# Moving the broadcast of the RMSNorm roots between two weight units, and VectorE's scaling between two weight splits

## The chip, the cores and the metric

One Trainium2 chip, all 8 cores, each running the same program on its own share of the tokens and its own copy of the weights' stream. The metric is the device time in microseconds of the slowest core. The engines of a core are TensorE (PE in the profile, its weight loads PEld), VectorE (DVE), ScalarE (ACT), GpSimd (POOL) and SyncE (SP); each works through its own queue of instructions in order, and semaphores tie the queues together.

## The reference

One layer of a hybrid backbone with 2048 latent and 128 context tokens, width 1024, everything in fp32. Cut to what matters here:

```python
h = rmsnorm(x, norm_g) * (1 + scale[:, None]) + shift[:, None]      # shift, scale, gate from c @ w_ada
q, k, v, o, z_a, g_if, u, v_b, z_b, g_a, g_b = split_cols(h @ w_in)
h_a, Cn, nn_, mn = mlstm_bidir(q * DH_A ** -0.5, k, v, if_pre, C0, n0, m0, n_chunks)
y_a = sigmoid(o) * h_a * silu(z_a)
y_b = u * spatial_gate(v_b, g_sgu, w_s, b_s, n_chunks) * silu(z_b)
merged = sigmoid(g_a) * (y_a @ w_proj_a) + sigmoid(g_b) * (y_b @ w_proj_b)
out = x + gate[:, None] * (merged @ w_out)                            # then one last rmsnorm
```

The scan state of the mLSTM needs keys, values and gates of all tokens, so every core normalises and modulates all of them; everything else it computes for its own tokens alone.

## The kernel before

**Tokens.** A core owns 2 of the 16 latent chunks of 128 tokens and 16 context tokens (272 columns, tile `hown`). The other 14 latent chunks are its remote tokens (tile `hrem`). The tokens are normalised in 17 units: 0 to 2 are own and context tokens, 3 to 16 the remote chunks, one each.

**Steps.** The program goes through a list of steps: 4 of modulation weights (0 to 3), then projections of the own tokens with 256 output columns each: q (4 to 7), o and z in turn (8 to 15), u and zb in turn (16 to 23), ga (24 to 27), gb (28 to 31). The kv steps from 32 on read the remote tokens. A projection step reads two weight units of 128 x 1024 fp32 from a ring of five slots. fp32 products are made from fp32r parts: ScalarE rounds a weight unit to `whi` (`split` at L580), VectorE subtracts to get the rest `wlo` (`split` at L1101), and TensorE multiplies three of the four pairs. So a step has 2 units of 24 matmuls (L828) into one of two PSUM blocks. `split` for a step's weights is called in the step before it.

**A unit's way.** For unit u the tables `SUMS_AT`, `ROOTS_AT`, `SCALED_AT` and `MODULATED_AT` fix the steps s, s+1, s+2, s+2, with s = 4 + (u-3)*7//5 for the remote ones. Their scales fall into steps 6, 7, 8, 10, 11, 13, 14, 15, 17, 18, 20, 21, 22 and 24.

- GpSimd squares and adds up over the 8 feature tiles (`tree`, L453 and L456) once unit u has landed; the load goes into one of three buffers `xt` and is issued by ScalarE (`load_x`, L584) once unit u-3 is scaled.
- TensorE sums over the partitions at the end of step s (`sum_squares`, L846), into the PSUM bank that unit u-2 used. It waits until that unit is scaled.
- VectorE takes the mean in step s+1 (`mean_square`, L1108), GpSimd raises it to -0.5 (`power`, L468; for most units behind the tree of u+1), VectorE writes it on a diagonal between the two weight splits (`diagonal`, L1118), and TensorE spreads it over all partitions with two matmuls by ones at the end of the same step (`spread`, L854).
- VectorE scales the raw tokens in step s+2, ahead of its weight splits (`scale`, L1125). ScalarE, after its own two weight splits, modulates with 8 instructions (L597) and rounds to fp32r (L603). VectorE subtracts one step later (`low`, L1154). TensorE computes the gates of four chunks at a time (L872, 16 matmuls of 512 columns), and turns them (L882).

**Queue order of one step i in 6 to 24.** TensorE: products of both weight units, `sum_squares` due at i, `spread` due at i, gates. VectorE: evacuation of step i-1 (z: after ScalarE's sigmoid, L1180 and L1181), mean, `scale`, gate rows, split, `diagonal`, split, `low`. ScalarE: evacuation of step i-1 (L612), two splits, wait for `scale`, load of u+3, modulation, rounding, store of the stage. SP streams the weights as slots come free.

Of the kernel before, what the change touches and what calls it, by code (L numbers as in the profile page):

```python
# [1 line left out]

# [119 lines left out]
def build(nc):  # L135
# [33 lines left out]
    with top:  # L169
# [170 lines left out]
        def unit_width(u):  # L340
            return UW if u == 0 else P
# [18 lines left out]
        def token_tiles(u):  # L360
            return [(0, P), (P, UW)] if u == 0 else [(0, P)]

        def norm_bank(u):

            return side[0] if u % 2 else side[2]
# [5 lines left out]
        ROOTS_AT, SCALED_AT, MODULATED_AT, GATES_AT = ({s: [] for s in range(-1, len(STEPS))} for _ in range(4))  # L371
        STEP_OF = []
        for u in range(NU):
            s = u + 1 if u < 3 else 4 + (u - 3) * 7 // 5
# [22 lines left out]
        def slot_of(n):  # L397
            return n % RING
# [22 lines left out]
        with nc.Block() as block:  # L421
# [321 lines left out]
            def _(pe):  # L743
# [15 lines left out]
                def full(inst, b):  # L759
                    inst.then_inc(side_full[b], 1)  # L760

                def block_products(s):
                    b = blk[s.p]
                    if s.i >= 2:
                        pe.wait_ge(*block_read(STEPS[s.i - 2]))
                    if s.kind in ("mod", "gate"):
                        if s.i == 0:
                            pe.wait_ge(c_split, 1)
                        for uu, n in enumerate(s.units):
                            pe.wait_ge(w_split, n + 1)  # L770
                            for k in range(2):
                                K = 2 * uu + k
                                at = C0 + 4 * K
                                for r in (1, 0):
                                    last = nc.tensor.matmul(b[:, 0, :], few[:, at:at + P], wring[r][:, slot_of(n), k * 512:(k + 1) * 512],  # L775
                                                            start=(K == 0 and r == 1), stop=(K == KT - 1 and r == 0))
                            last.then_inc(w_used, 1)
                    elif s.kind == "kv":
                        if s.j == 0:
                            pe.wait_ge(h_ready, 3 + 2 * s.g + 2)  # L780
                        for uu, n in enumerate(s.units):
                            if s.g == 0:
                                pe.wait_ge(w_split, n + 1)
                            for c in range(2):
                                for k in range(2):
                                    K = 2 * uu + k
                                    for q, (l, r) in enumerate(PASSES):
                                        last = nc.tensor.matmul(b[:, c, :], hrem[l][:, 2 * s.g + c, K, :],  # L788
                                                                wring[r][:, slot_of(n), k * 512:(k + 1) * 512],
                                                                start=(K == 0 and q == 0), stop=(K == KT - 1 and q == 2))  # L790
                            if s.g == GROUPS - 1 and uu < 3:
                                last.then_inc(w_used, 1)
                        last.then_inc(w_used if s.g == GROUPS - 1 else kv_done, 1)
                    elif s.kind in ("v", "vb"):

                        for c in range(OWNC + 1):
                            lo = CTXO + c * P
                            out = b[:, c // 2, (c % 2) * DH:(c % 2 + 1) * DH]
                            for uu, n in enumerate(s.units):
                                pe.wait_ge(w_split, n + 1)  # L800
                                for k in range(4):
                                    K = 4 * uu + k
                                    for q, (l, r) in enumerate(PASSES):
                                        last = nc.tensor.matmul(out, hown[l][:, K, lo:lo + P], wring[r][:, slot_of(n), k * DH:(k + 1) * DH],  # L804
                                                                start=(K == 0 and q == 0), stop=(K == KT - 1 and q == 2))
                                if c == OWNC:
                                    last.then_inc(w_used, 1)
                    else:

                        src, lo, hi = {"kT": (hown, CTXO, HO), "pb": ((ybhi, yblo), 0, TOK), "pa": ((yahi, yalo), 0, TOK),  # L810
                                       "out": ((mghi, mglo), 0, TOK)}.get(s.kind, (hown, 0, TOK))
                        if s.kind == "q" and s.j == 0:
                            pe.wait_ge(first_ready, 1)
                        elif s.kind == "pb" and s.j == 0:
                            pe.wait_ge(yb_made, 1)
                        for uu, n in enumerate(s.units):
                            pe.wait_ge(w_split, n + 1)
                            if s.kind == "q" and s.j == 0 and uu == 1:
                                pe.wait_ge(h_ready, 2)
                            for f in range(2):  # L820
                                for k in range(4):
                                    K = 4 * uu + k
                                    if s.kind == "pa" and s.j == 0 and f == 0 and K in [lo for lo, _ in YA_TILES]:
                                        pe.wait_ge(ya_made, [lo for lo, _ in YA_TILES].index(K) + 1)
                                    if s.kind == "out" and s.j == 0 and f == 0 and K % 2 == 0:
                                        pe.wait_ge(mg_made, K // 2 + 1)
                                    for q, (l, r) in enumerate(PASSES):
                                        last = nc.tensor.matmul(b[:, f, 0:hi - lo], wring[l][:, slot_of(n), k * DH + f * P:k * DH + (f + 1) * P],  # L828
                                                                src[r][:, K, lo:hi], start=(K == 0 and q == 0), stop=(K == KT - 1 and q == 2))
                            last.then_inc(w_used, 1)  # L830
# [19 lines left out]
                def spread(u):  # L850

                    pe.wait_ge(diag_done, u + 1)
                    for lo, hi in token_tiles(u):
                        last = nc.tensor.matmul(norm_bank(u)[:, P + lo:P + hi], ones[0:hi - lo, :], rdiag[0:hi - lo, u % 2, lo:hi],  # L854
                                                start=True, stop=True)
                    last.then_inc(bcast_done, 1)
# [142 lines left out]
                for s in STEPS:  # L999
                    i = s.i  # L1000
# [6 lines left out]
                        sum_squares(2)  # L1007
                    if i in (2, 3):
                        turn_rows(i - 2)
                    block_products(s)  # L1010
                    if i == 3:
                        turn_rows(2)
                    for u in SUMS_AT[i]:
                        if u != 2:
                            sum_squares(u)
                    for u in ROOTS_AT[i]:
                        spread(u)
                    for n in GATES_AT[i - 1] if i else []:
                        turn_gates(n)
                    for n in GATES_AT[i]:  # L1020
# [57 lines left out]
            def _(dve):  # L1078
# [33 lines left out]
                def diagonal(u):  # L1112
                    dve.wait_ge(pow_done, u + 1)
                    if u >= 2:
                        dve.wait_ge(bcast_done, u - 1)
                    for t, (lo, hi) in enumerate(token_tiles(u)):
                        w = hi - lo
                        last = nc.vector.tensor_scalar(rdiag[0:w, u % 2, lo:hi], ident[0:w, 0:w], rcol[0:w, u % 2, t:t + 1], None, ALU.mult)  # L1118
                    last.then_inc(diag_done, 1)

                def scale(u):

                    w = unit_width(u)
                    dve.wait_ge(bcast_done, u + 1)
                    nc.vector.tensor_tensor(h_raw(1, u), raw_x(u), norm_bank(u)[:, P:P + w].unsqueeze(1).broadcast_to([P, KT, w]),  # L1125
                                            ALU.mult).then_inc(xhat_done, 1)
# [382 lines left out]
                for s in STEPS:  # L1509
                    i = s.i  # L1510
# [18 lines left out]
                        mean_square(u)  # L1529
                    if i != 4:  # L1530
                        for u in SCALED_AT[i]:
                            scale(u)
                    for n in GATES_AT[i - 1] if i else []:
                        w = GROUPED[n][1] * P
                        dve.wait_ge(rows_full, n + 1)
# [30 lines left out]
                    for k, n in enumerate(next_units(s) if i != 3 else []):  # L1566
                        split(n)
                        if k == 0:
                            for u in ROOTS_AT[i]:
                                diagonal(u)  # L1570
                    if i == FIRST["kv"]:
                        chain_slots()
                    for u in MODULATED_AT[i - 1] if i > 5 else []:
# [131 lines left out]
```

## Time and profile before

| | us |
|---|---|
| median of 3 runs | 877.41 (877.07 to 883.3) |
| profiled execution, slowest core's device time | 878.4 |
| its span (first to last instruction, core 5) | 876.8 |
| spans of the 8 cores | 867.8 to 876.8 |
| granted TensorE clock, mean of the cores | 0.970 to 0.979 |
| busy: PE 822.9, DVE 459.1, ACT 304.2, POOL 150.6 | 94%, 52%, 35%, 17% |

Times in the profile are microseconds from the start of the span; durations of groups are means in nanoseconds. "idle before <- X" is the time in which an engine stood still ahead of an instruction, with what it waited for. A granted clock of 1.00 is 2.4 GHz, and a mean below that is a stretch with part of it at 1.2 GHz. A chain of work is followed back from the last instruction to what released each step of it.

### The profile page before, as it was taken

How to read it: one execution, taken by the hardware profiler on the slowest of the kernel's cores; microseconds unless marked ns; L12 is line 12 of the kernel's file. 1: busy time of each engine (PE TensorE's matmuls, PEld its weight loads, DVE VectorE, ACT ScalarE, POOL GpSimd, SP SyncE). 2: the span in 40 equal slices, each digit the busy share in tenths (PEclk: the TensorE clock that was granted, in tenths of full speed). 3: DMA queues.
4: the chain of work that ended last, by engine and by line, in shares of the span. 5: the costliest groups of instructions: out<-in, count | busy, mean ns of one | idle time of the engine just before them, and what ended most of it. 6: DMA issues, size and time to landing. Idle time of an engine off the chain costs nothing.

```text
span 876.8 us, 13492 instructions; the slowest of 8 cores (867.8 to 876.8 us)
## 1 busy us (share of the span) xinstructions
PE 822.9 (94%) x5018; PEld 746.5 (85%) x5018; DVE 459.1 (52%) x721; ACT 304.2 (35%) x492; POOL 150.6 (17%) x132
## 2 busy tenths in 40 slices
PE   4729989999999999999999999999999999999995
PEld 2529989899999888888888888888999999988994
DVE  3896987888553222322332233223433467668773
ACT  4445685658444111211120112111335232334330
POOL 0675855673000000000000000000010000000011
PEclk9669999999999999999999999999999999999997
DMA  8846675656566000210031002000485533345851
GB/s 247 246 157 190 211 235 158 191 169 217 164 194 213 0 1 1 96 49 1 1 96 48 1 14 84 25 1 24 145 268 182 197 122 82 121 169 210 217 146 75
DMA packets 32815, 108.91 MB, mean 124 GB/s; under 512 B 3676, under 2 KB 5980, under 8 KB 32112
## 3 DMA queue, kind: packets, MB, share of 16 engines
q1 hardware_dynamic: 21888, 77.15, 29.6%
q0 software_dynamic: 3744, 16.36, 5.2%
q10 hardware_dynamic: 7120, 14.55, 4.9%
q8 instruction: 41, 0.67, 0.3%
q14 instruction: 22, 0.18, 0.1%
HBM read 97.15 MB, written 10.90 MB: 123 GB/s over the span
## 4 chain that ended last, share of the span: by engine, by line
PE 80%; DVE 7%; DMA 5%; issue 3%; ACT 2%; POOL 2%; ACTq 0%; SPq 0%; DVEq 0%; POOLq 0%
PE blk L788 35%; PE blk L828 23%; PE blk L804 8%; PE side L899 5%; DMA wlo_raw<-w_units 3%; DVE wlo L1101 2%; PE side L872 2%; PE side L939 1%; PE blk L775 1%; DVE rdiag L1118 1%; ACT whi L580 1%; PE side L937 1%; DMA xt<-x_own 1%; PE side L918 1%; PE side L997 1%
## 5 line engine op out<-in xcount | busy, mean ns | idle before, releaser
L788 PE MATMUL blk<-whi,hrem 128*128 128x512 f32 x896 | 280.6, 389 | 0.0
L1101 DVE TENSOR_TENSOR wlo<-wlo_raw,whi 128x1024 fp32r<-128x1024 f32 x142 | 189.1, 1356 | 88.5 <-ACT whi L580 86.2
L828 PE MATMUL blk<-hown,whi 128*128 128x272 f32 (+1 forms) x1024 | 206.2, 298 | 0.0
L788 PEld LDWEIGHTS blk<-whi,hrem 128*128 128x128 f32 x896 | 168.2, 188 | 34.3
L580 ACT ACTIVATE whi<-wlo_raw 128x1024 fp32r<-128x1024 f32 x144 | 147.3, 1053 | 112.0 <-DMA wlo_raw<-w_units 111.0
L788 PE MATMUL blk<-wlo,hrem 128*128 128x512 f32 x448 | 174.5, 389 | 0.0
L828 PEld LDWEIGHTS blk<-hown,whi 128*128 128x128 f32 x1024 | 167.1, 191 | 0.1
L828 PE MATMUL blk<-hown,wlo 128*128 128x272 f32 (+1 forms) x512 | 154.9, 302 | 10.0 <-DVE hown L1145 10.0
L1186 DVE SCALAR_TENSOR_TENSOR kslot<-blk,ew,kslot 128x256 fp32r<-128x256 f32 x56 | 27.1, 483 | 210.2 <-ACT vslot L623 210.2
L621 ACT ACTIVATE kslot<-blk,ew 128x256 fp32r<-128x256 f32 x56 | 26.7, 476 | 253.1 <-PE blk L788 232.7
L828 PEld LDWEIGHTS blk<-hown,wlo 128*128 128x128 f32 x512 | 98.0, 191 | 10.5 <-issue 10.1
L788 PEld LDWEIGHTS blk<-wlo,hrem 128*128 128x128 f32 x448 | 84.2, 188 | 16.5
L804 PE MATMUL blk<-whi,hown 128*128 128x256 f32 x384 | 69.9, 282 | 0.0
L456 POOL TENSOR_TENSOR hrem_raw<-hrem_raw 128x512 f32<-128x512 f32 (+2 forms) x42 | 64.2, 1529 | 6.4 <-POOL hrem_raw L456 0.5
L501 POOL DMA_DIRECT2D state_d<-run_state x4 | 2.1, 537 | 343.2 <-DVE run_state L1245 343.2
L804 PEld LDWEIGHTS blk<-whi,hown 128*128 128x128 f32 x384 | 59.4, 188 | 0.1
L804 PE MATMUL blk<-wlo,hown 128*128 128x256 f32 x192 | 54.0, 281 | 0.0
L597 ACT ACTIVATE hrem_raw<-hrem_raw,modT,modA 128x128 f32<-128x128 f32 x112 | 44.9, 485 | 25.3 <-DVE hrem_raw L1125 25.2
L899 PEld LDWEIGHTS side<-vslot,kslot 128*128 128x128 f32 x336 | 44.1, 189 | 2.1
L899 PE MATMUL side<-vslot,kslot 128*128 128x258 f32 x336 | 44.9, 282 | 0.0
L775 PE MATMUL blk<-wlo,few 128*128 128x512 f32 x48 | 24.8, 517 | 16.2 <-DVE wlo L1101 16.2
L804 PEld LDWEIGHTS blk<-wlo,hown 128*128 128x128 f32 x192 | 36.1, 188 | 0.0
(254 smaller groups left out, 974.0 us busy)
## 6 DMA issues: line engine op xcount, KB each, us to landing
wlo_raw<-w_units SPq DMA_DIRECT2D x144, 512.0 KB, 4.5
xt<-x_rem ACTq DMA_DIRECT2D x14, 512.0 KB, 5.4
own_d<-stage ACTq DMA_DIRECT2D x20, 272.0 KB, 4.5
run_state<-state POOLq DMA_DIRECT2D x4, 514.0 KB, 6.6
state_d<-run_state POOLq DMA_DIRECT2D x4, 514.0 KB, 4.4
Sh<-state_d POOLq DMA_DIRECT2D x4, 514.0 KB, 4.9
state_out<-Sh POOLq DMA_DIRECT2D x4, 514.0 KB, 5.9
uz<-own_d POOLq DMA_DIRECT2D x1, 1088.0 KB, 13.5
```

The costliest lines, as they stand in the source:

```text
L456: op = nc.gpsimd.tensor_tensor(sq[:, 0:half, :], sq[:, 0:half, :], sq[:, half:2 * half, :], ALU.add)
L580: nc.scalar.activation(wring[0][:, slot_of(n), :], wraw[:, slot_of(n), :], ACT.Copy).then_inc(w_hi, 1)
L597: last = nc.scalar.activation(h32[:, k, lo:hi], h32[:, k, lo:hi], ACT.Identity, bias=modT[:, k, j:j + 1], scale=modA[:, k, j:j + 1])
L621: nc.scalar.activation(kslot[m % SLOTS][0], b[:, c, 0:DH], ACT.Copy, scale=ew[:, 2 * s.g + c, s.j:s.j + 1])
L775: last = nc.tensor.matmul(b[:, 0, :], few[:, at:at + P], wring[r][:, slot_of(n), k * 512:(k + 1) * 512], start=(K == 0 and r == 1), stop=( ...
L788: last = nc.tensor.matmul(b[:, c, :], hrem[l][:, 2 * s.g + c, K, :], wring[r][:, slot_of(n), k * 512:(k + 1) * 512], start=(K == 0 and q = ...
L804: last = nc.tensor.matmul(out, hown[l][:, K, lo:lo + P], wring[r][:, slot_of(n), k * DH:(k + 1) * DH], start=(K == 0 and q == 0), stop=(K ...
L828: last = nc.tensor.matmul(b[:, f, 0:hi - lo], wring[l][:, slot_of(n), k * DH + f * P:k * DH + (f + 1) * P], src[r][:, K, lo:hi], start=(K ...
L872: last = nc.tensor.matmul(side[1][:, 0:w], few[:, at:at + P], src, start=(K == 0 and r == 1), stop=(K == KT - 1 and r == 0))
L899: last = nc.tensor.matmul(side01[:, a, 0:DV], kslot[m % SLOTS][l][:, a * P:(a + 1) * P], vslot[m % SLOTS][r], start=(c == 0 and q == 0), s ...
L1101: nc.vector.tensor_tensor(wring[1][:, slot_of(n), :], wraw[:, slot_of(n), :], wring[0][:, slot_of(n), :].bitcast(F32), ALU.subtract).then_ ...
L1186: nc.vector.scalar_tensor_tensor(out=kslot[m % SLOTS][1], in0=b[:, c, 0:DH], scalar=ew[:, 2 * s.g + c, s.j:s.j + 1], in1=kslot[m % SLOTS][ ...
```

## The change

For the remote units (u of 3 and more) `spread(u)` leaves the end of the step s+1 and is issued in step s+2, between the 24 products of the step's first weight unit and the 24 of its second. VectorE's `scale(u)` stays in step s+2 but goes from its place ahead of both weight splits to the place between them, behind `diagonal` of the unit due there. Units 0 to 2 stay as they were. ScalarE, GpSimd and SP keep their programs. (The first part of the file loses 13 empty lines, so line numbers after the change are 13 lower up to the first edit.)

```diff
@@ -759,7 +746,7 @@
                 def full(inst, b):
                     inst.then_inc(side_full[b], 1)
 
-                def block_products(s):
+                def block_products(s, between):
                     b = blk[s.p]
                     if s.i >= 2:
                         pe.wait_ge(*block_read(STEPS[s.i - 2]))
@@ -817,6 +804,9 @@
                             pe.wait_ge(w_split, n + 1)
                             if s.kind == "q" and s.j == 0 and uu == 1:
                                 pe.wait_ge(h_ready, 2)
+                            if uu:
+                                for u in between:
+                                    spread(u)
                             for f in range(2):
                                 for k in range(4):
                                     K = 4 * uu + k
@@ -1007,14 +997,15 @@
                         sum_squares(2)
                     if i in (2, 3):
                         turn_rows(i - 2)
-                    block_products(s)
+                    block_products(s, [u for u in SCALED_AT[i] if u >= 3])
                     if i == 3:
                         turn_rows(2)
                     for u in SUMS_AT[i]:
                         if u != 2:
                             sum_squares(u)
                     for u in ROOTS_AT[i]:
-                        spread(u)
+                        if u < 3:
+                            spread(u)
                     for n in GATES_AT[i - 1] if i else []:
                         turn_gates(n)
                     for n in GATES_AT[i]:
@@ -1529,7 +1520,8 @@
                         mean_square(u)
                     if i != 4:
                         for u in SCALED_AT[i]:
-                            scale(u)
+                            if u < 3:
+                                scale(u)
                     for n in GATES_AT[i - 1] if i else []:
                         w = GROUPED[n][1] * P
                         dve.wait_ge(rows_full, n + 1)
@@ -1568,6 +1560,9 @@
                         if k == 0:
                             for u in ROOTS_AT[i]:
                                 diagonal(u)
+                            for u in SCALED_AT[i]:
+                                if u >= 3:
+                                    scale(u)
                     if i == FIRST["kv"]:
                         chain_slots()
                     for u in MODULATED_AT[i - 1] if i > 5 else []:
```

## Rows read from the trace of the kernel before

**Rows 1.** The page, chain of work that ended last, share by engine.

```profile
PE 80%; DVE 7%; DMA 5%; issue 3%; ACT 2%; POOL 2%; ACTq 0%; SPq 0%; DVEq 0%; POOLq 0%
```

**Rows 2.** Waits, 77.5 to 222 us: total, times, longest.

```profile
ACT hrem_raw L597 <- DVE hrem_raw L1125: 23.6, 9, 5.9
...
PE side L854 <- DVE rdiag L1118: 7.2, 5, 2.4
...
PE side L846 <- POOL hrem_raw L456: 0.6, 1, 0.6
```

**Rows 3.** Windows: length, busy PE, PEld, DVE, ACT, POOL, clock, DMA share, GB/s.

```profile
77.74:221.83 144.09, 136.29 (x1003) 132.57 (x1002) 122.51 (x116) 99.05 (x168) 88.99 (x61) 0.98 0.65 200
128.77:137.26 8.49, 6.09 (x24) 4.91 (x23) 6.50 (x6) 3.46 (x6) 7.17 (x6) 0.80 0.46 129
```

**Rows 4.** Timeline, TensorE, ends of steps 12 and 16: start, length.

```profile
131.45 0.46 PE L854 MATMUL side<-rdiag,cst 128*128 128x128 f32 x2 [2.40 <-DVE rdiag L1118]
...
165.87 0.35 PE L854 MATMUL side<-rdiag,cst 128*128 128x128 f32 x1 [2.07 <-DVE rdiag L1118]
```

**Rows 5.** Chain of work in order of time, 77 to 222 us.

```profile
131.91 5.35 PE side L872 x16
137.26 6.06 PE blk L828 x48
...
166.38 7.63 PE blk L828 x48
...
218.28 3.71 PE side L872 x16
```

**Rows 6.** Groups by line, 77.7 to 222 us: busy, mean ns.

```profile
L1101 DVE TENSOR_TENSOR wlo<-wlo_raw,whi 128x1024 fp32r<-128x1024 f32 x36 | 56.6, 1582 | 7.6 <-ACT whi L580 7.6
...
L580 ACT ACTIVATE whi<-wlo_raw 128x1024 fp32r<-128x1024 f32 x38 | 38.6, 1052 | 5.4 <-DMA wlo_raw<-w_units 4.5 <-DVE stage L1181 0.8
...
L1154 DVE TENSOR_TENSOR hrem<-hrem_raw,hrem 128x1024 fp32r<-128x1024 f32 x13 | 22.3, 1715 | 0.0
...
L1118 DVE TENSOR_SCALAR rdiag<-cst,rcol 128x128 f32<-128x128 f32 x13 | 11.7, 901 | 4.5 <-POOL rcol L468 4.5
```

**Rows 7.** Timeline, VectorE and ScalarE, unit 5 in step 8.

```profile
96.55 1.21 DVE L1125 TENSOR_TENSOR hrem_raw<-xt,side 128x1024 f32<-128x1024 f32 x1
...
98.22 3.21 ACT L597 ACTIVATE hrem_raw<-hrem_raw,modT,modA 128x128 f32<-128x128 f32 x8 [1.91 <-DVE hrem_raw L1125]
101.52 1.06 ACT L603 ACTIVATE hrem<-hrem_raw 128x1024 fp32r<-128x1024 f32 x1
...
102.92 0.62 ACT L612 ACTIVATE stage<-blk 128x544 f32<-128x544 f32 x1 [0.34 <-PE blk L828]
```

**Rows 8.** Timeline, GpSimd, VectorE and TensorE, step 6.

```profile
78.79 1.90 POOL L453 TENSOR_TENSOR hrem_raw<-xt 128x1024 f32<-128x1024 f32 x1 [6.14 <-DMA xt<-x_rem]
80.82 3.57 POOL L456 TENSOR_TENSOR hrem_raw<-hrem_raw 128x512 f32<-128x512 f32 x3
...
85.08 0.29 DVE L1118 TENSOR_SCALAR rdiag<-cst,rcol 128x128 f32<-128x128 f32 x1 [3.31 <-POOL rcol L468]
...
85.74 0.36 PE L828 MATMUL blk<-hown,wlo 128*128 128x272 f32 x1
```

**Rows 9.** DMA issues, 77 to 222 us: count, KB, median us to landing.

```profile
xt<-x_rem ACTq DMA_DIRECT2D x11, 512.0 KB, 5.3
```

**Rows 10.** Timeline, GpSimd and VectorE, step 14.

```profile
146.54 1.90 POOL L453 TENSOR_TENSOR hrem_raw<-xt 128x1024 f32<-128x1024 f32 x1
...
146.92 2.59 DVE L1101 TENSOR_TENSOR wlo<-wlo_raw,whi 128x1024 fp32r<-128x1024 f32 x1
149.44 1.31 DVE L1118 TENSOR_SCALAR rdiag<-cst,rcol 128x128 f32<-128x128 f32 x1
```

**Rows 11.** Timeline, TensorE, first product of step 25.

```profile
228.96 0.39 PE L828 MATMUL blk<-hown,wlo 128*128 128x272 f32 x1
```

**Rows 12.** Chain of work in order of time, 240 to 300 us.

```profile
275.49 21.77 PE blk L788 x96
```

## The prediction

> **What bounds the kernel.** I began with the page's chain and the view of cores. The chain that ended last is 80% TensorE [rows 1], so time counts only where TensorE waits or is clocked down, and the remote-token units 3 to 16 pass through steps 6 to 24 alone. There I asked who waits. Between 77.5 and 222 us TensorE waits 7.2 us in five places for the diagonal of the roots and 0.6 us for GpSimd's tree, while ScalarE waits 23.6 us for VectorE's scaled tokens [rows 2]. Of 144.1 us from step 6 to step 24 VectorE is busy 122.5, ScalarE 99.1 [rows 3]. VectorE is nearly as full as TensorE; ScalarE's slack is that wait.
>
> The longest wait, 2.40 us before 131.45, has a second price: the stretch from 128.77 to 137.26 was granted 0.80 of the clock, part of it at the 1.2 GHz level rather than 2.4, and its 16 gate products took 5.35 us where the same 16 took 3.71 later [rows 3 to 5]: 1.6 us. The like wait before step 17 (2.07 us) was followed by 48 products in 7.63 us, where 6.06 is usual [rows 4, 5]: 1.5. What could be gained is therefore 7.8 + 3.1 = 10.9 us.
>
> **The change, part by part.** No operation is added or taken away. On TensorE, 14 broadcasts of two matmuls (about 0.23 us each with what follows) go from the end of step s+1 to the middle of step s+2, 3.1 us later: no work saved. On SP nothing moves: its weight issues follow the weights' use. On VectorE, scale(u) leaves its place ahead of both weight splits and stands after the first split and after diagonal(u+1), ahead of the second split. It waits there for the middle of TensorE's step; queued behind it are the second split, low(u-1) and the next step's evacuation. The second split is due half a step into the next step, so that cover holds.
>
> What is not covered is ScalarE. Its order is unchanged: evacuate, two weight roundings, then wait for the scaled tokens, issue the load of unit u+3, eight modulations, one rounding, the spill. So the first rounding of the next step's weights stands behind the previous unit's. Before, VectorE scaled without needing that rounding. Now scale(u) stands behind split-first, which needs it: a loop of one step. Its links [rows 6, 7]: scale ends, 0.5 us to the first modulation (the load's issue within it), eight modulations and rounding 4.3, evacuation by ScalarE 0.5 (not after q and u), rounding of the weights 1.0, VectorE's split 1.58 (mean of 36), diagonal 0.90 (mean of 13; absent where no root is due), scale 1.2. That is 9.4 us after q or u, 9.9 otherwise, when units follow in consecutive steps, and TensorE's step takes 6.2 (48 products in 6.06, the sums, the turn from one to the next; 6.4 with a broadcast). TensorE's next step needs split-first, which ends 1.2 to 2.1 us ahead of scale's end. A step without a unit gives time back. VectorE itself also limits: two splits 3.2, low 1.7, scale 1.2 and diagonal 0.9 make 7.0 in a full step before any evacuation [rows 6, 7].
>
> GpSimd's powers stand behind trees, trees behind loads that ScalarE now issues later (5.3 us to land; a square and tree of 5.6 us alone [rows 8, 9]). Step 6 shows what that does at once: diagonal(4) waited for GpSimd until 85.08, as the tree of unit 5 waited 6.14 us for its load [rows 8]. That load is issued for unit 2, which doesn't move. So scale(3), which stood at the head of this step, comes after 85.3 and ends 86.5. The sum of squares of unit 5 shares unit 3's bank and waits for it at the end of step 6: TensorE is idle from 83.8 to 86.6. That is a new wait of 2.8 in place of the 1.1 us that the sum and the diagonal cost there, with clock loss 1.5. Step 7 began at 85.74 before [rows 8].
>
> I walked the queues with these durations, each engine in its program order, a step's start being the later of TensorE's own end and its split-first. Step 6 starts at 77.5; step 7 at 86.8. Scale(4): 86.5 + 4.8 + 1.0 = 92.3 for the rounded weights, + 1.58 + 0.9 + 1.2 = 96.0. Step 7 is slow by 1.5 and has 2.9 of gates, so step 8 starts at 97.6. Scale(5): 96.0 + 4.8 + 1.0 + 1.58 + 1.2 = 104.6 (no diagonal here). Step 9 at 105.0; ScalarE is free at 109.4, evacuates, has the weights at 110.9, split 112.5, so step 10 waits until then. Onward the same way, starts of steps 11 to 25: 119.3, 129.2, 140.8, 148.3, 155.6, 165.6, 175.1, 185.3, 192.8, 201.1, 210.7, 218.1, 228.3, 239.7, 247.1; scales of units 6 to 16 end at 121.2, 130.2, 147.1, 157.6, 166.6, 183.6, 193.6, 210.5, 220.0, 229.4, 245.8. Step 25 began at 228.96 before [rows 11]. The shift is 247.1 - 229.0 = 18.1 us.
>
> The same as a sum: TensorE's waits are 2.8 (end of 6), 1.2 and 0.8 (9, 10), 3.0 (11), 1.5 (13, 14), 3.0 (15), 1.7 (16), 2.0 (19), 2.0 (20), 3.8 (22), in all 21.8. The clock takes 1.5 after each of the four longest and 1 after two of 2.0: 8.0. Together 29.8, less 10.9 removed, is 18.9; the walk's rounded steps make it 18.1. After step 25 TensorE is the chain without a gap up to and through the kv steps, where the chain's pieces are all TensorE's [rows 12], so the shift reaches the end whole. The profiled execution took 878.4 us (span 876.8), 1.0 above the median of 877.4; 877.4 + 18.1 = **895.5**.
>
> The one unknown size is how often VectorE and GpSimd block one another. Alone I put a split at 1.2 us, as the scale of the same shape, and a diagonal at 0.29 [rows 7, 8]; next to GpSimd's square and tree one took 2.59 and 1.31 [rows 10]. From below, with no meeting at all (splits and lows 1.2, diagonals 0.29), the same walk ends at 232.1, a shift of +3. From above, the square of unit u+3 starts 5.7 us after a scale's end (0.4 + 5.3), and split-first at 5.7 to 6.4 after it: they could meet almost every time. About eight splits then cost 2.6 rather than 1.58: +8, a shift of +26. I take the means, since the total of meetings, 13 trees, is the same.
>
> The row shows a split that began 0.4 us behind a square of 1.90 us and took 2.59, the square's remaining 1.5 and about its own time [rows 10]. The Trainium skill, page SBUF — State Buffer, section "SBUF: two separate sides", says that the port pair shared by VectorE and GpSimd is an exclusive lock held for a whole instruction, which the later one waits out. The trace agrees with 2.59. By that rule, with every square ahead of a split, the sum would be the +26 of the upper bound; by the means of the rows it is +18.
>
> **Rivals.** First, the loop is there but meetings mostly fall on VectorE's uncritical work (low, second split): +3 to +8, about 882. For it: VectorE has idle time, 22 us of 144. Against: the timing above puts the square on split-first.
>
> Second, on the other side: faster. The broadcast no longer waits for the diagonal and TensorE runs on, as the removed waits of 2.40 and 2.07 say; VectorE and ScalarE catch up in the five of nineteen steps (9, 12, 16, 19, 23) without a unit. All 10.9 us come back: 866.5. It decides where the loop's link is under about 7 us a step, averaged with the empty steps. Against: 1.2 + 0.5 + 4.3 + 0.5 + 1.0 + 1.2 = 8.7 even without any meeting, and step 6's wait needs no loop at all.
>
> Third, the meetings lock in phase: +26, 903.
>
> Fourth, the broadcast's move alone does nothing, as 0.23 us is 0.23 us wherever it stands, and TensorE's lost waits return as waits for split-first of equal size: within 1% of before. It is the first rival's neighbour and is counted with it.
>
> **How the numbers follow.** The loop with mean durations: 6 in 10, own range 886 to 902. Nearly uncontended or equal exchange: 22 in 100, 880 to 886. Phase-locked: 12 in 100, 902 to 907. Faster: 6 in 100. The range 880 to 905 leaves out the faster case and the end of the locked one and some error of the walk, less than 2 in 10. One per cent is 8.8 us, about what a measurement here can tell from none. Slower by more than that: the 12 and 58 of the 60, so 0.70; within: 0.24; faster: 0.06.
>
> **What would show it.** Right: TensorE's waits for the diagonal gone, in their place waits for VectorE's split (L1101) at steps 10, 12, 16, 20 and 23 and for the sum of squares at the end of step 6; ScalarE's wait for weights or for scaled tokens moved to the middle of the steps; more stretches below 1.00 clock; step 25 near 247. Wrong: step 7 starting before 86, so that step 6's account fails; steps 12 or 16 without a gap, so that the loop does not bind; splits near 1.2 with step 25 near 232; or a later stage that takes up the shift.

## The result, and the profile after

The changed kernel takes 902.8 us (median of 9 runs) against 877.8 (median of 10): ratio 1.028, interval 1.026 to 1.031. It is 25 us slower. The forecast was 895.5, 18 us slower, with 880 to 905 as its range. A second measurement of the changed kernel, at the end of the study, gave 901.5 and 1.027 (1.024 to 1.029). In some executions, of the kernel before as of others, the cores of one die ran at a lower granted clock and took longer; all ratios leave these out.

The slowest core of the profiled execution is core 0, span 901.0 us. The chain that ended last has less TensorE in it than before [rows 1], and ScalarE has 6% where it had 2%:

```profile
PE 75%; DVE 7%; ACT 6%; issue 4%; DMA 4%; POOL 3%; ACTq 1%; DVEq 0%; POOLq 0%; SPq 0%
```

The waits between 77 and 250 us (total, times, longest) answer to [rows 2]:

```profile
ACT hrem_raw L584 <- DVE hrem_raw L1116: 69.3, 14, 9.1
...
DVE wlo L1092 <- ACT whi L567: 27.2, 9, 5.2
...
PE blk L818 <- DVE wlo L1092: 15.1, 7, 2.9
DVE rdiag L1109 <- POOL rcol L455: 10.3, 8, 5.3
...
PE side L836 <- DVE hrem_raw L1116: 6.5, 3, 3.0
...
PE side L844 <- DVE wlo L1092: 1.3, 2, 0.8
```

TensorE waits for the diagonal no more. It waits 15.1 us for VectorE's weight split and 6.5 us for scaled tokens ahead of a sum of squares. ScalarE's wait for the scaled tokens has tripled from 23.6, and VectorE's wait for ScalarE's rounding went from 7.6 us [rows 6] to 27.2. That is a ring: ScalarE waits for VectorE's `scale`, VectorE for ScalarE's rounding.

The windows (columns as in [rows 3]) of step 6 to step 25 and of two slow steps:

```profile
76.54:251.97 175.43, 152.53 (x1061) 148.75 (x1060) 117.50 (x119) 100.83 (x175) 86.52 (x61) 0.92 0.55 168
129.88:137.68 7.80, 7.80 (x51) 7.80 (x51) 5.03 (x5) 6.26 (x12) 3.83 (x3) 0.78 0.50 147
168.81:176.34 7.53, 7.53 (x50) 7.53 (x50) 4.74 (x5) 5.99 (x12) 3.82 (x3) 0.81 0.45 145
```

The same stretch of the same core took 150.1 us before, from 75.86 to 226.00:

```profile
75.86:226.00 150.14, 143.38 (x1058) 139.51 (x1057) 123.32 (x119) 103.98 (x179) 90.41 (x61) 0.98 0.63 195
```

The stage is 25.3 us longer, and that is nearly all of the 26.8 us by which this core's span grew (874.2 to 901.0). VectorE is busy for less time than before (117.5 against 123.3): its weight splits took 1.36 us in the mean, and 1.58 before [rows 6]. All engines have room, and all wait.

The ring itself, on the timelines of VectorE, ScalarE and, in the last line, GpSimd, from the scale of unit 6 in step 10 to that of unit 7 in step 11:

```profile
120.16 1.22 DVE L1116 TENSOR_TENSOR hrem_raw<-xt,side 128x1024 f32<-128x1024 f32 x1
...
127.73 2.00 DVE L1092 TENSOR_TENSOR wlo<-wlo_raw,whi 128x1024 fp32r<-128x1024 f32 x1 [5.23 <-ACT whi L567]
129.65 1.21 DVE L1116 TENSOR_TENSOR hrem_raw<-xt,side 128x1024 f32<-128x1024 f32 x1
...
121.83 3.19 ACT L584 ACTIVATE hrem_raw<-hrem_raw,modT,modA 128x128 f32<-128x128 f32 x8 [7.39 <-DVE hrem_raw L1116]
125.11 1.06 ACT L590 ACTIVATE hrem<-hrem_raw 128x1024 fp32r<-128x1024 f32 x1
...
126.08 0.61 ACT L599 ACTIVATE stage<-blk 128x544 f32<-128x544 f32 x1
126.58 1.99 ACT L567 ACTIVATE whi<-wlo_raw 128x1024 fp32r<-128x1024 f32 x2
...
126.76 1.89 POOL L440 TENSOR_TENSOR hrem_raw<-xt 128x1024 f32<-128x1024 f32 x1 [6.99 <-DMA xt<-x_rem]
```

Read in order: scale ends 121.38, modulation from 121.83, rounding to 126.2, evacuation, the first weight unit rounded at 127.6, VectorE's split-first (its split of the next step's first weight unit) from 127.73, scale ends 130.86. One link is 9.5 us where a TensorE step is 6.3. TensorE's step 12 begins when that split is done:

```profile
129.88 0.36 PE L818 MATMUL blk<-hown,wlo 128*128 128x272 f32 x1 [2.66 <-DVE wlo L1092]
...
251.97 0.39 PE L818 MATMUL blk<-hown,wlo 128*128 128x272 f32 x1
```

The second line is the start of step 25, which was at 226.0 on this core.

### The profile page after: what moved, and what is told of

Read it like the earlier page. It is cut to its first block, busy times and chain, and to the rows that moved or that the text cites. A ratio compares the mean times of both kernels' runs of the same rounds, so it can differ in the third digit from the quotient of the medians.

```text
span 901.0 us, 13492 instructions; the slowest of 8 cores (895.0 to 901.0 us)
## 1 busy us (share of the span) xinstructions
PE 833.0 (92%) x5018; PEld 756.7 (84%) x5018; DVE 448.4 (50%) x721; ACT 302.4 (34%) x492; POOL 149.8 (17%) x132
## 4 chain that ended last, share of the span: by engine, by line
PE 75%; DVE 7%; ACT 6%; issue 4%; DMA 4%; POOL 3%; ACTq 1%; DVEq 0%; POOLq 0%; SPq 0%
PE blk L775 34%; PE blk L818 20%; PE blk L791 8%; PE side L889 4%; ACT hrem_raw L584 3%; DMA wlo_raw<-w_units 3%; ACT whi L567 2%; PE side L929 2%; PE blk L762 2%; DVE wlo L1092 1%; DVE hrem_raw L1116 1%; PE side L927 1%; POOL rcol L455 1%; POOL hrem_raw L443 1%; PE side L862 1%
## 5 line engine op out<-in xcount | busy, mean ns | idle before, releaser
L1092 DVE TENSOR_TENSOR wlo<-wlo_raw,whi 128x1024 fp32r<-128x1024 f32 x142 | 181.2, 1297 | 105.7 <-ACT whi L567 103.4
L818 PE MATMUL blk<-hown,whi 128*128 128x272 f32 (+1 forms) x1024 | 215.3, 306 | 0.0
L818 PE MATMUL blk<-hown,wlo 128*128 128x272 f32 (+1 forms) x512 | 160.3, 313 | 25.5 <-DVE wlo L1092 15.1
L818 PEld LDWEIGHTS blk<-hown,whi 128*128 128x128 f32 x1024 | 174.8, 200 | 0.1
L818 PEld LDWEIGHTS blk<-hown,wlo 128*128 128x128 f32 x512 | 102.7, 201 | 26.2 <-issue 25.9
L443 POOL TENSOR_TENSOR hrem_raw<-hrem_raw 128x512 f32<-128x512 f32 (+2 forms) x42 | 58.2, 1385 | 6.4 <-POOL hrem_raw L443 0.5
L762 PE MATMUL blk<-wlo,few 128*128 128x512 f32 x48 | 25.3, 528 | 17.7 <-DVE wlo L1092 17.7
```

What stands on the lines that cost most here:

```text
L443: op = nc.gpsimd.tensor_tensor(sq[:, 0:half, :], sq[:, 0:half, :], sq[:, half:2 * half, :], ALU.add)
L1092: nc.vector.tensor_tensor(wring[1][:, slot_of(n), :], wraw[:, slot_of(n), :], wring[0][:, slot_of(n), :].bitcast(F32), ALU.subtract).then_ ...
```

## The experiments

All edits are against the changed kernel unless something else is said, and all ratios are against the kernel before on the same chip. 1% is 8.8 us. A dotted line marks what is left out of an edit or a view.

### Which half of the change costs the time

**Only VectorE's half**: the broadcast goes back to the end of the step before.

```diff
-                    block_products(s, [u for u in SCALED_AT[i] if u >= 3])
+                    block_products(s, [])
...
                     for u in ROOTS_AT[i]:
-                        if u < 3:
-                            spread(u)
+                        spread(u)
```

> VectorE's half of the change alone: scale(u) stands between the weight splits, the broadcast stays at the end of the step before. Theory (the loop split-first, scale, modulation, rounding of the next weights, split-first costs the time, wherever the broadcast stands): 900 to 908 us, since the loop is untouched and TensorE's waits for the diagonal come back on top or in place of the waits for split-first. Rival (the broadcast in the middle of the step delays the scaled tokens and so costs the time): near 878, as the kernel before.

Measured: 906.3 us, ratio 1.033 (1.029 to 1.036). The whole loss is there without the broadcast's move. TensorE's waits for the diagonal are back, in place of most of those for the weight split (window 76 to 250 us):

```profile
PE side L844 <- DVE rdiag L1108: 14.7, 5, 5.2
...
PE blk L818 <- DVE wlo L1091: 5.7, 3, 2.6
```

**Only TensorE's half**: the broadcast between the two units, `scale(u)` at the head of VectorE's step.

```diff
                         for u in SCALED_AT[i]:
-                            if u < 3:
-                                scale(u)
+                            scale(u)
...
-                            for u in SCALED_AT[i]:
-                                if u >= 3:
-                                    scale(u)
```

> TensorE's half alone: the broadcast stands between the two weight units, scale(u) at the head of VectorE's step as before. Theory (loop through VectorE's order): the loop is gone, VectorE waits up to 3.4 us at the head of a step instead; 874 to 886 us, and at the end of step 6 no wait of 3 us, since scale(3) no longer stands behind diagonal(4). Rival (the broadcast's place costs the time): 898 to 905.

Measured: 876.9 us, ratio 0.999 (0.996 to 1.003). The late broadcast costs nothing, and gains nothing. Its waits (window 76 to 250 us) say why:

```profile
DVE hrem_raw L1116 <- PE side L844: 14.4, 7, 4.0
...
PE blk L818 <- DVE wlo L1092: 7.7, 9, 1.6
```

VectorE stands 14.4 us at the head of its steps for the broadcast and hands TensorE its weights late, 7.7 us in place of the 7.2 for the diagonal [rows 2]. Both kernels together settle that the cause is VectorE's order and not where the broadcast stands.

### Which link of VectorE's order

**ScalarE's rounding one unit ahead.** In step i the first unit of step i+2 is rounded ahead of the modulation.

```diff
+                def rounded_at(i):
+                    units = next_units(STEPS[i])
+                    if 5 < i <= 25:
+                        units = units[1:]
+                    if 5 <= i < 25:
+                        units = units + STEPS[i + 2].units[:1]
+                    return units
...
-                    for n in next_units(s):
+                    for n in rounded_at(i):
                         split(n)
```

> The changed kernel with one thing more: in steps 5 to 25 ScalarE rounds the weight units one unit earlier, so that the first unit of step i+2 is rounded ahead of the modulation of step i. Both moved pieces stay. Theory: this cuts the loop, because split-first no longer stands behind the modulation: 868 to 887 us, only the wait at the end of step 6 (about 3 us and 1.5 of clock) stays. Rival (VectorE and GpSimd are simply too full, or the broadcast is too late): stays above 895.

Measured: 888.9 us, ratio 1.012 (1.008 to 1.015). It takes back 12 to 15 us, less than the whole, and misses the expected range by 2. What is left, in the view of waits (76 to 250 us), hangs on the scaled tokens and on GpSimd's powers:

```profile
DVE rdiag L1117 <- POOL rcol L455: 14.6, 13, 6.8
...
PE side L844 <- DVE hrem_raw L1124: 8.5, 3, 3.9
```

**Half of the modulation.** This kernel leaves 4 of the 8 feature tiles of every remote unit unmodulated; the link gets 1.6 us shorter and no order changes.

```diff
-                            modulate(u)
+                            modulate(u, HALVES[0] if u >= 3 else range(KT))
```

> The changed kernel with 4 of the 8 modulations of every remote unit left out (the other feature tiles go on unmodulated), which shortens ScalarE's link by 1.6 us and changes no order. Theory: each of about 9 links on the path gives 1.6 us and part of the clock loss goes with the gaps: 881 to 890 us. Rival (VectorE's own work or GpSimd's trees bound the stage): above 897.

Only two runs can be used, too few for a ratio: 886.4 and 892.9 us, the profiled one the first. That is 10 to 16 us for 1.6 us per unit of ScalarE in a stage where ScalarE is busy 101 of 175 us: it is on the path by order, not by load.

**`scale(u)` ahead of `diagonal(u+1)`**, both still between the splits.

```diff
                         if k == 0:
-                            for u in ROOTS_AT[i]:
-                                diagonal(u)
                             for u in SCALED_AT[i]:
                                 if u >= 3:
                                     scale(u)
+                            for u in ROOTS_AT[i]:
+                                diagonal(u)
```

> The changed kernel with scale(u) ahead of diagonal(u+1), both still between the weight splits. Theory: there is a second coupling beside the loop, GpSimd's power ahead of the scaling. Taking it out removes the 3.0 us wait at the end of step 6 with its 1.5 of clock, and 0.3 to 1.3 us of diagonal from some six links: 890 to 897. Rival (only ScalarE's loop counts): 900 to 904.

Measured: 892.7 us, ratio 1.012 (1.009 to 1.015). A diagonal has 0.29 us of work of its own, and its place is worth about 13 us. (The kernel before took 882.7 us beside it, so the ratio says more than the time.) The waits for the sum of squares are down from 6.5 us to this one (window 76 to 250):

```profile
PE blk L818 <- DVE wlo L1092: 14.4, 9, 3.0
PE side L836 <- DVE hrem_raw L1116: 1.3, 1, 1.3
```

The waits for split-first, ScalarE's ring, stay at 14.4. The two cuts are different.

**Both cuts at once.**

> Both cuts together: ScalarE's rounding one unit ahead as in x3, and scale(u) ahead of diagonal(u+1) as in x5. The waits left in x3 (3.9, 1.2 and 3.4 us for the sum of squares, which wait for scales behind a diagonal) should go: 872 to 881 us, level with the kernel before. Rival (the broadcast in mid-step keeps a price of its own of 10 us or more): stays at 886 to 890.

Measured: 886.5 us, ratio 1.004 (1.002 to 1.007), against 882.7 for the kernel before on that chip. The time itself lies in the rival's range, the ratio makes it 881.4 at the 877.8 of the first measurement, just above the theory's 881. 20 to 21 of the 23 to 25 us are gone with both pieces of the change still in place. What the 4 us that are left are is open. The trace has one new wait that could hold them: ScalarE, which now rounds a unit earlier, waits 13.9 us for the weights' transfer, where it waited 1.7 in the changed kernel.

### What the meetings and the clock are worth

**Short trees.** Two of the three additions of GpSimd's tree are left out for units 5 to 16, so sums of squares are of two feature tiles.

```diff
-                    for half in (4, 2, 1):
+                    for half in (4, 2, 1) if u < 5 else (1,):
```

> The changed kernel with two of the three additions of GpSimd's tree left out for units 5 to 16 (the sums of squares are then of two feature tiles, so the normalisation is another one). Measures what the meetings of VectorE with GpSimd and the length of the trees cost. By the walk, from the means to no meeting at all is 15 us; the additions are two thirds of GpSimd's time in a unit, the square stays: 889 to 895. Rival (meetings cost nothing on the path): 900 to 904.

Measured: 898.2 us in the one run that can be used, 15.5 above the 882.7 of the kernel before beside it, where the changed kernel is 23 to 25 above. One run is too few for a ratio, and the traces say more. From the start of step 6 to that of step 25, cores 0 to 3, 6 and 7 of the profiled execution took 162.6 to 165.9 us, where the eight cores of the changed kernel took 172.7 to 175.4. So the two additions are worth some 10 us of the stage, in the 8 to 14 that were expected, and the rival, for which they cost nothing, falls. It is not the weight splits that got shorter: their mean on core 0 is 1342 ns, 1356 with the full trees, and cores of one kernel differ by more. VectorE's waits for GpSimd's power fell from 10.3 to 5.1 us, and two links of the ring got shorter, as the part on the prediction shows.

**Products in the gaps.** 16 unused products ahead of six waits for split-first keep TensorE at work.

```diff
+                        for m in range(16 if s.i in (10, 12, 16, 17, 20, 23) else 0):
+                            nc.tensor.matmul(b[:, 0, 0:TOK], hown[0][:, m % KT, 0:P], hown[0][:, m % KT, 0:TOK], start=True, stop=True)
                         for uu, n in enumerate(s.units):
                             pe.wait_ge(w_split, n + 1)
```

> The changed kernel with 16 unused products (about 2.0 us, into the block that the step then overwrites) ahead of the wait for split-first in steps 10, 12, 16, 17, 20 and 23, where TensorE waits 1.7 to 2.9 us. They keep it at work in the waits and change nothing else. Theory: the clock stays up in these steps, but the next split-first is set by ScalarE and VectorE, so most of what the clock took was waiting time anyway: 898 to 903 us. Rival (the lost clock adds to the path in full, five times about 1.4 us): 893 to 897.

> The changed kernel once more on this chip, as the yardstick for x10: 901 to 904 us, ratio 1.026 to 1.031.

Measured: 903.5 us, ratio 1.027 (1.025 to 1.030); the changed kernel beside it 901.5, ratio 1.027. Over 76 to 250 us the clock was 0.98 where the changed kernel has 0.92, TensorE's waits for split-first fell from 15.3 to 4.7 us, as the unused products stand in them, and the time did not move. From the scale of unit 3 to that of unit 16 it took 163.2 us, and 163.4 in the changed kernel. So in the ring the clock that falls after a wait costs nothing, as the next wait takes up what a slow step lost. One slow step is not followed by a wait, the last one, 23. In the changed kernel's chain of work it runs through to step 25 without a gap, and its loss stands in the time (its 48 products took 7.63 us, and 6.06 in the kernel with the unused products):

```profile
233.44 7.63 PE blk L818 x48
241.06 3.72 PE side L862 x16
```

The kernel with the unused products can't give this back: in steps 17 and 23 they end about 1 us after split-first is done (182.05 and 236.40) and hold up the step. In most of the stage TensorE is off the path, and the chain of work of this kernel shows what is on it (125 to 180 us, start and length):

```profile
141.33 1.39 POOL rcol L455
142.72 1.87 POOL hrem_raw L440
...
144.72 2.23 POOL hrem_raw L443
...
150.14 0.52 POOL rcol L455
...
150.82 0.06 DVE rdiag L1111
...
151.02 1.23 DVE hrem_raw L1118
```

The power of unit 8, then the square and tree of unit 10, then the power of unit 9, its diagonal, and only then the scaling of unit 8.

### Versions between the two

**The broadcast after 12 of the 48 products, `scale` at the head.** VectorE's part of the edit is that of "Only TensorE's half"; TensorE's is this:

```diff
-                            if uu:
-                                for u in between:
-                                    spread(u)
                             for f in range(2):
+                                if uu == 0 and f == 1:
+                                    for u in between:
+                                        spread(u)
```

> scale(u) at the head of VectorE's step as in the kernel before, the broadcast of the next step's unit after the first 12 of a step's 48 products, about 1.5 us into it, not 3.1 as in x2. VectorE waited 14.4 us for the broadcast in x2 and TensorE 7.7 us for split-first. Theory: half of both goes, and the waits for the diagonal with their clock loss stay away: 868 to 874 us. Rival (VectorE is full, so TensorE waits as long, at another place): 876 to 879.

Measured: ratio 0.997 (0.995 to 0.999), 879.0 us beside 882.7. That is 2.6 us faster, where 4 to 10 were expected. TensorE's waits for split-first fell from 7.7 to 4.9 us and VectorE's for the broadcast from 14.4 to 4.7, but VectorE's waits for ScalarE's rounding rose from 8.6 to 14.5.

**The same with the rounding one unit ahead.**

> x7 with ScalarE's rounding one weight unit ahead. In x7 VectorE waited 14.5 us for ScalarE's rounding and TensorE 4.9 us for split-first. Theory: both go, and the kernel is 2 to 5 us under x7: 870 to 874. Rival (the unit rounded ahead waits for its transfer, 13 us in x6, and holds up the modulation behind it): 876 to 880.

Measured: 879.7 us, ratio 1.001 (0.999 to 1.002). Nothing on top, with the earlier gain of 2.6 us lost as well: the rival's side. ScalarE's wait for the transfer of the weights that it rounds early is now its longest (76 to 250 us):

```profile
ACT whi L567 <- DMA wlo_raw<-w_units: 26.1, 17, 3.0
```

**The kernel before, with the gates ahead of the broadcast** at the end of a step.

```diff
-                    for u in ROOTS_AT[i]:
-                        spread(u)
                     for n in GATES_AT[i - 1] if i else []:
                         turn_gates(n)
                     for n in GATES_AT[i]:
                         gates(n)
+                    for u in ROOTS_AT[i]:
+                        spread(u)
```

> The kernel before with one edit in TensorE's program: at the end of a step the gate products (3 to 4 us in steps 7, 12, 17 and 23) come ahead of the broadcast. VectorE's order is untouched. The waits of 1.3 us (step 7) and 2.4 us (step 12) for the diagonal are covered, with 1.6 us of clock, 5.3 in all. Theory, after x10: TensorE's wait counts only where VectorE and ScalarE do not set the next one, so part of it comes back: 873 to 877 us, ratio 0.994 to 0.999. Rival (all of it is gained): 872.5, ratio 0.994 or less. Other rival (the scaled tokens come 3 us later in steps 8, 13, 18 and 24 and cost as much): 878 or more.

Measured: 876.6 us beside 879.4, ratio 0.996 (0.995 to 0.998): 3.4 us faster than the kernel before, the best of the study. The waits of steps 7 and 12 are gone, and a part of them comes back later, the longest at the ends of steps 14 and 16 (1.7 and 2.1 us). The waits between 76 and 226 us:

```profile
PE side L854 <- DVE rdiag L1118: 6.0, 5, 2.1
DVE rdiag L1118 <- POOL rcol L468: 5.7, 5, 3.3
```

Of 5.3 us covered, 3.4 reach the end.

## Why the prediction was right, and where its size was off

**The direction and the mechanism held.** The loop of one step was foreseen with its links (they add up to 9.5 and 10.0 us, 0.1 more than the prediction has), and four kernels take it apart as it was told: with VectorE's half alone the loss is there, with TensorE's alone it isn't; a rounding ahead of the modulation, or a shorter modulation, takes 10 to 16 us back. TensorE's waits came at the ends of steps 6, 9, 11, 15, 16, 19 and 22, as forecast, with 3.0, 2.1, 2.7, 2.9, 1.7, 2.5 and 2.8 us where 2.8, 1.2, 3.0, 3.0, 1.7, 2.0 and 3.8 were. Their sum with the smaller ones is 22.9 us; 21.8 were foretold. The account of step 6 (scale(3) behind a diagonal that waits for GpSimd) came out at 9.4 us from the start of the step to the scale's end, 9.0 foretold.

**The size was 18 and is 25.** On the stage: 175.4 us measured from step 6 to step 25, 169.6 in the walk (77.5 to 247.1), and the reference is 150.1 on core 0 against the 151.2 of core 5, which the walk used. So 25.3 us stand against 18.4. Of the 6.9 us between them, 1.1 is that reference, 0.4 the way to scale(3), 1.3 the end after the last scale, and 4.1 lie between the scales of units 3 and 16: 163.4 us measured, 159.3 walked. The term that was mis-sized is the diagonal. The prediction priced it as 0.90 us of VectorE, with GpSimd's power always ready outside step 6. The walk's three links that are most too short are those with a diagonal behind a late mean: unit 7 to 8 took 18.2 and not 16.9, 8 to 9 11.7 and not 10.5, 10 to 11 18.2 and not 17.0, together 3.7. The ten others miss by up to 0.8 us on this side and 1.5 on the other, and add 0.4. The trace after, GpSimd and VectorE, at the first of them:

```profile
138.11 1.40 POOL L455 TENSOR_TENSOR rcol<-rcol,neghalf 128x1 f32<-128x1 f32 x1 [4.12 <-DVE rcol L1099]
139.47 1.89 POOL L440 TENSOR_TENSOR hrem_raw<-xt 128x1024 f32<-128x1024 f32 x1
141.51 5.42 POOL L443 TENSOR_TENSOR hrem_raw<-hrem_raw 128x512 f32<-128x512 f32 x3
146.89 0.55 POOL L455 TENSOR_TENSOR rcol<-rcol,neghalf 128x1 f32<-128x1 f32 x1
...
147.61 0.29 DVE L1109 TENSOR_SCALAR rdiag<-cst,rcol 128x128 f32<-128x128 f32 x1 [1.01 <-POOL rcol L455]
147.82 1.21 DVE L1116 TENSOR_TENSOR hrem_raw<-xt,side 128x1024 f32<-128x1024 f32 x1
```

The walk started tree(10) when its load had landed, near 136 (5.7 us after scale(7), as the prediction has it). In GpSimd's program it stands behind power(8), and power(8) waits for the mean of step 12, which stands behind the evacuation of step 11, and that behind ScalarE's modulation of unit 7. So the order is power(8), 7.4 us of square and tree, power(9), diagonal(9), scale(8), and scale(8) ends at 149.0 where the walk had 147.1. That is the step that failed: the prediction counted the trees behind the loads and not behind the previous power. The kernel with short trees shows it. There power(9) waits for its mean and no longer for the tree, and the links 7 to 8 and 10 to 11 take 16.9 and 17.0 us on each of cores 0, 1 and 3, the walk's own figures:

```profile
132.92 1.39 POOL L455 TENSOR_TENSOR rcol<-rcol,neghalf 128x1 f32<-128x1 f32 x1 [8.08 <-DVE rcol L1099]
134.28 1.89 POOL L440 TENSOR_TENSOR hrem_raw<-xt 128x1024 f32<-128x1024 f32 x1
136.31 1.39 POOL L443 TENSOR_TENSOR hrem_raw<-hrem_raw 128x128 f32<-128x128 f32 x1
139.00 1.99 POOL L455 TENSOR_TENSOR rcol<-rcol,neghalf 128x1 f32<-128x1 f32 x1 [1.30 <-DVE rcol L1099]
```

The link 8 to 9 stays at 11.7 there, so it has another cause. Where the mean and the diagonal are due with only split-first between them, the diagonal costs more than 0.9 as well. In the changed kernel:

```profile
156.05 1.21 DVE L1092 TENSOR_TENSOR wlo<-wlo_raw,whi 128x1024 fp32r<-128x1024 f32 x1
157.85 1.77 DVE L1109 TENSOR_SCALAR rdiag<-cst,rcol 128x128 f32<-128x128 f32 x1 [0.58 <-POOL rcol L455]
159.54 1.21 DVE L1116 TENSOR_TENSOR hrem_raw<-xt,side 128x1024 f32<-128x1024 f32 x1
```

0.58 of waiting and 1.77 for the diagonal, which meets the square that GpSimd begins at 157.64. With `scale` ahead of `diagonal` this link takes 9.4 us, and that kernel shows the worth of the whole coupling, 13 us.

**The sum over waits and clock was no second proof.** It had 8.0 us for the clock; eight slow blocks in the trace add 11.5 (each against its usual 3.27 or 6.29 us), and the kernel with products in the gaps shows that between the scales of units 3 and 16 they lengthen nothing. Only the last of them stands in the time. The walk was right to take the later of TensorE's end and split-first; the sum beside it agreed because it was made from the same walk. The same holds for "what could be gained is 10.9 us": with the waits for the diagonal gone, the two kernels with the scaling at the head gained 0 and 2.6 us.

**The rivals.** Few meetings (+3 to +8) and the phase-locked case (+26) both took the meeting of VectorE with GpSimd for the open size. The time fell near the locked case's 903, and in part that is luck. The mean of all splits went down, 1.58 to 1.36 us, but the ring is paid for by split-first alone. Of the nine that waited for ScalarE, seven took 1.47 to 2.11 us, 1.82 in the mean, and each of the seven began while GpSimd was squaring, as the locked case says. They did not take its 2.6: seven times the 0.24 above 1.58 are 1.7 us, and not the 8 that it adds. The rule of the Trainium skill (SBUF — State Buffer, "SBUF: two separate sides"), that the later of the two waits the other out, agrees with this trace too: the split at 127.73 above takes 2.00 us beside a square from 126.76 to 128.65. GpSimd's operations get longer beside VectorE's too, and so this sits in the failed step as well: the three additions of tree(10) took 5.42 us where they took 3.57 in [rows 8], and power(8) 1.40 where power(9) took 0.55. That the change would be faster fell, and so did the equal exchange: split-first is waited for more than twice as long as the diagonal was.

## What to carry to other kernels

Before an instruction is moved within an engine's queue, write down what it now stands behind and follow that round all engines until it closes: here `scale` behind `split` made a ring of 9.5 us in a step of 6.3, on engines that are each busy 57 to 67% of the stage. Walk every queue in program order, the helper engine's above all: the prediction went wrong in the one queue (GpSimd's) in which it let work start when its data had come. And when the bound is a ring over other engines, a TensorE wait that is removed, or a clock that is kept up, is worth next to nothing as long as another wait stands behind it: look for the link that can be taken out, not for the gap.

## What was not expected of the hardware

Whether TensorE's clock falls after a wait did not follow its length. In the changed kernel, 24 products took 4.77 us after a wait of 2.13 us in step 10, and 4.79 after one of only 1.29 at the end of step 13, both at a granted clock of 0.63, so partly at 1.2 GHz. They took the usual 3.26 after 2.54 us ahead of step 20, where the granted clock stayed at 1.00, which is 2.4 GHz:

```profile
206.60:209.86 3.26, 3.26 (x27) 3.26 (x27) 3.26 (x3) 2.48 (x3) 2.97 (x3) 1.00 0.22 73
```

Six of the seven waits of over 2 us were followed by a slow block of 1.2 to 1.5 us more, and so were the two of 1.29 and 1.72 us; those of 0.8 us and less were not. The prediction's 1.5 us for each of the four longest was right in size, and its sum for the clock was short because it counted six slow blocks where there were eight.
